# One of three weight sums of the up-projection formed by an accumulating transfer instead of a GpSimd addition

### What is the reference?

```python
def conv_ffn(h, w_up, conv_w, conv_b, w_down):
    u = h @ w_up                      # (256, 2048) @ (2048, 11264)
    ch = u.shape[-1]
    u = lax.conv_general_dilated(u, conv_w[:, None, :], window_strides=(1,),
                                 padding=((CONV_W - 1, 0),),
                                 dimension_numbers=('NWC', 'WIO', 'NWC'),
                                 feature_group_count=ch) + conv_b
    a, g = jnp.split(u, 2, axis=-1)
    return (a * jax.nn.gelu(g)) @ w_down
```

### What was edited?

For the stage named in `MOVED`, B12 + B22 is formed by a transfer from B22 to B12, both in the ring slot in SBUF, that adds to its destination. GpSimd issues it after the drain that follows s1, and TensorE waits for its semaphore before the fifth product. Each transfer covers 128 partitions x 8 rows x 512 B, 512 KB. Two semaphores of the first block become one, with the waits' counts added up.

```diff
+        MOVED = ("up2",)
...
             group_ready(eng, name, u, g)
             eng.tensor_tensor(s1, B11, B12, ALU.add)
             eng.drain()
+            if name in MOVED:
+                eng.dma_start(B12, B22, accum_op=ALU.add).then_inc(sem("weights_moved_together"), 16)
             eng.tensor_tensor(s2, s1, B22, ALU.add)
-            eng.tensor_tensor(B12, B12, B22, ALU.add)
+            if name not in MOVED:
+                eng.tensor_tensor(B12, B12, B22, ALU.add)
             eng.drain()
             eng.tensor_tensor(s4, s2, B21, ALU.add).then_inc(sem(f"weights_summed_by_{SUMMED_BY[name]}"), 1)
...
+                    if n == 4 and name in MOVED:
+                        pe.wait_ge(sem("weights_moved_together"), 16 * (u + 1))
                     for j in range(pairs):
...
-            pool.dma_start(arena[:, 4096:4096 + 512], row_of("lora", 0)).then_inc(sem("lora_loaded"), 16)
-            pool.dma_start(rw["gl"], row_of("lora", 1)).then_inc(sem("lora_loaded"), 16)
+            pool.dma_start(arena[:, 4096:4096 + 512], row_of("lora", 0)).then_inc(sem("rw1_constants_in"), 16)
+            pool.dma_start(rw["gl"], row_of("lora", 1)).then_inc(sem("rw1_constants_in"), 16)
...
-            dve.wait_ge(sem("lora_loaded"), 32)
+            dve.wait_ge(sem("rw1_constants_in"), 32)
...
-            pool.dma_start(inv_M, l_units).then_inc(sem("inverse_moved"), 16)
+            pool.dma_start(inv_M, l_units).then_inc(sem("rw1_constants_in"), 16)
...
-            dve.wait_ge(sem("inverse_moved"), 16)
+            dve.wait_ge(sem("rw1_constants_in"), 48)
```

### Where does the old version spend its time?

One profiled execution on the slowest core, in us unless ns is written; L12 is line 12 of the kernel. 1 busy time (PEld: TensorE's weight loads), 2 busy tenths in 40 slices (PEclk: granted clock), 3 DMA queues, 4 the chain that ended last, 5 costly groups with the idle time before them and its releaser, 6 DMA issues.

```text
span 3849.2 us, 67389 instructions
## 1 busy us (share of the span) xinstructions
PE 3729.7 (97%) x29050; PEld 3506.3 (91%) x29050; DVE 1886.3 (49%) x3284; ACT 590.1 (15%) x1321; POOL 1380.1 (36%) x799
## 2 busy tenths in 40 slices
PE   9999999999999999999999999999898999999997
PEld 7888888889989999999999998878696899999997
DVE  2444426572334623111125547471633788888655
ACT  0333311111110111000000000131602211111001
POOL 0000000045546774777760000000350677775000
PEclk9999999999999999999999999999999999999999
DMA  6565665456664553444444554436342344444452
GB/s 258 196 231 211 219 238 189 175 181 225 209 206 173 222 187 144 160 169 176 165 159 162 173 203 164 169 121 171 125 165 109 133 159 172 176 162 162 163 177 84
DMA packets 124442, 677.61 MB, mean 176 GB/s; under 512 B 32208, under 2 KB 38608, under 8 KB 93808
## 3 DMA queue, kind: packets, MB, share of 16 engines
q1 hardware_dynamic: 88784, 584.37, 42.5%
q0 software_dynamic: 11824, 43.00, 3.8%
q10 hardware_dynamic: 23536, 45.92, 3.3%
HBM read 619.99 MB, written 53.25 MB: 175 GB/s over the span
## 4 chain that ended last, share of the span: by engine, by line
PE 91%; DVE 4%; ACT 1%; DVEq 1%; issue 1%; DMA 0%; ACTq 0%; SPq 0%; POOL 0%
PE product_bank L583 56%; PE product_bank L644 25%; PE product_bank L411 2%; PE product_bank L889 1%; PE mixer_bank L1587 0%; PE mixer_bank L1601 0%; PE mixer_bank L1418 0%; DVE arena L1449 0%; PE mixer_bank L800 0%; DVE yT L1446 0%; DVE yT L1161 0%; PE mixer_bank L2644 0%; PE mixer_bank L1410 0%; PE mixer_bank L2678 0%; ACT xT L1116 0%
## 5 line engine op out<-in xcount | busy, mean ns | idle before, releaser
L644 PE MATMUL product_bank<-hT,weight_ring 128*128 128x256 f32 x2752 | 608.6, 380 | 2.5 <-ACT out_stage L683 1.7
L644 PEld LDWEIGHTS product_bank<-hT,weight_ring 128*128 128x128 f32 x2752 | 522.1, 191 | 76.0 <-issue 4.5
L583 PE MATMUL product_bank<-hT,weight_ring 128*128 128x128 f32 x4128 | 518.7, 277 | 12.4 <-DVE out_stage L624 8.4
L583 PEld LDWEIGHTS product_bank<-hT,weight_ring 128*128 128x128 f32 x4128 | 490.0, 193 | 16.8 <-DVE out_stage L624 9.0
L583 PE MATMUL product_bank<-arena,weight_ring 128*128 128x128 f32 x3360 | 419.7, 275 | 1.4 <-DVE hT L624 1.4
L583 PEld LDWEIGHTS product_bank<-arena,weight_ring 128*128 128x128 f32 x3360 | 397.1, 192 | 3.6 <-DVE hT L624 1.6
L618 DVE TENSOR_TENSOR arena<-product_bank,arena 128x128 f32<-128x128 f32 x125 | 36.3, 291 | 640.7 <-PE product_bank L583 639.8
L550 POOL TENSOR_TENSOR arena<-weight_ring 128x1024 f32<-128x1024 f32 x87 | 207.1, 2380 | 353.0 <-PE product_bank L583 277.7
L553 POOL TENSOR_TENSOR weight_ring<-weight_ring 128x1024 f32<-128x1024 f32 (+1 forms) x155 | 331.2, 2137 | 0.0
L3111 DVE SCALAR_TENSOR_TENSOR arena<-arena 128x256 f32<-128x256 f32 x176 | 322.2, 1869 | 14.4 <-ACT arena L3076 11.1
L583 PE MATMUL product_bank<-xT,weight_ring 128*128 128x128 f32 x2144 | 273.9, 277 | 10.4 <-ACT xT L1116 10.4
(11 more groups left out here) (580 smaller groups left out, 5317.4 us busy)
## 6 DMA issues: line engine op xcount, KB each, us to landing
weight_ring<-in_weights SPq DMA_DIRECT2D x212, 2048.0 KB, 8.0
weight_ring<-in_weights SPq DMA_DIRECT2D x132, 512.0 KB, 5.7
weight_ring<-in_weights SPq DMA_DIRECT2D x64, 384.0 KB, 5.7
units<-out_stage ACTq DMA_DIRECT2D x87, 256.0 KB, 7.8
rwkv_keep<-arena ACTq DMA_DIRECT2D x16, 1282.0 KB, 6.1
arena<-units POOLq DMA_DIRECT2D x47, 256.0 KB, 4.5
arena<-rwkv_keep SPq DMA_DIRECT2D x8, 1280.0 KB, 12.0
arena<-units SPq DMA_DIRECT2D x27, 256.0 KB, 8.6
```

The source lines that it names most:

```text
L583: mm = pe.matmul(bank[:, at * P:at * P + P], lhs[:, j, :], rhs[:, j, :], start=g == 0 and n in (0, 3) and j == 0, stop=g == n_groups - 1 a ...
L644: mm = pe.matmul(psg[b][:, half * T:half * T + T], lhs, rhs, start=k == 0, stop=k == 15)
```

### What were the times without the change?

| what | value |
| --- | --- |
| time, median of 3 runs | 3845.78 us (3845.76 to 3848.34) |
| span of the profiled execution | 3849.2 us |
| TensorE busy | 3729.7 us, 97% of the span |
| GpSimd busy | 1380.1 us, 36% |
| VectorE busy | 1886.3 us, 49% |
| share of TensorE in the chain that ended last | 91%, of it 56% of the span at L583 |
| GpSimd additions at L553, whole kernel | 155, 331.2 us |
| software (GpSimd) DMA queue | 11824 packets, 43.00 MB, 3.8% of 16 engines |

### What happened to the run time?

Slower: a run takes 0.91% more time than it did.

The changed kernel takes 3885.22 us (median of 4 runs, 3877.32 to 3885.68) against 3847.06 us of the kernel before (4 runs, 3845.76 to 3851.34). The medians are 38.2 us apart; the ratio of the runs is 1.0091, 95% interval 1.0079 to 1.0103, that is slower by about 35 us.

What follows compares the result with a forecast made beforehand. It took TensorE to bound the up-projection at 12.51 us a unit: gain near 0 from the dropped addition, transfer hidden, at most 1 or 2 us over the stage for added waits. Predicted 3847 us, range 3841 to 3955.

Steps and rivals of the forecast that it cites:

- likeliest case: Whole kernel: time within 0.2% of the kernel before, chance 0.57; predicted time 3847 us.
- TensorE bounds the stage: Up-projection, 44 units: TensorE busy for all 100 of 100 us at full clock; a unit takes 12.51 us.
- taking an addition off GpSimd buys nothing: Up-projection: one 2.54 us GpSimd addition a unit goes, but is off the path; gain near 0.
- about 17 us of latency are covered: Up-projection: transfer issued near 3300.5 us, result wanted by TensorE's fifth product at 3317.54, about 17 us of latency covered.
- the DMA engines keep up: Up-projection: weights 5.75 us a unit plus transfer 4.7 us make 10.4 us, under 12.51, so the transfer hides.
- The way to a slower time that was named: Up-projection: accumulation also reads its destination, transfer takes 9.3 us, DMA-bound unit 15.1 us, kernel about 3953 us.
- the chance of 0.38 for a slower kernel: Whole kernel: slower than before by over 0.2%, chance 0.38.
- the merged semaphores change nothing: First block's two semaphores merged into one: same counts and same order, so no effect on time.

### Why was the prediction wrong in its likeliest case?

The main cause: a GpSimd drain that stands behind a GpSimd-issued transfer waits until that transfer has landed. The change put the transfer between the two drains of each unit's sums, and so made the last sum, s4, wait for 7.7 us of transfer. GpSimd idled 3.88 us a unit there. Its sums, which took 9.84 us of a unit of 12.51 before and left it 2.67 us of waiting for TensorE, became a row of 13.1 us, longer than TensorE's unit, although an addition of 2.54 us was gone. With the transfer moved behind the second drain, and nothing else changed, the kernel took 3850.83 us, the same as before (ratio 1.000, 0.999 to 1.0009); with the transfer left in place and that drain taken out (s4 then leaves out B22), 3849.29 us.

- That TensorE bounds the stage, and that taking an addition off GpSimd buys nothing, was right. With the transfer behind the drain the time is that of the kernel before, and GpSimd waits 3.1 us a unit for TensorE again, for 2.67 us before.
- That about 17 us of latency are covered, from the issue to the fifth product, was right as far as it goes (17.0 us in the trace), and it is the step that failed. It followed the transfer only to the consumer that waits on its semaphore, TensorE's fifth product, which indeed never waited for it. GpSimd's own drain comes 3.9 us after the issue and waits for the landing. The deadline that counts is that one: s1 2.36, the gap 0.55, the landing 7.7, the gap 0.15 and s4 2.35 make 13.1 us in a row on GpSimd, against TensorE's 12.51. Measured were 13.35 us a unit, with a few waits for TensorE in between. (13.35 - 12.51) x 40 is 34 us, the loss.
- That the DMA engines keep up, with 4.7 us for the transfer and 5.75 for the weights, 10.4 of 12.51, was right, and the size was good. The trace of the changed kernel has 4.2 and 5.9 us. With the transfer behind the drain the engines were busy for 0.84 of 12.51 us, 10.5 us.
- The way to a slower time that was named, a doubled transfer that makes the DMA engines the bound at 15.1 us a unit, did not happen: with the transfer placed behind the drain, the DMA engines were busy 0.84 of the time and TensorE stayed full. The range held the measured time by luck: its upper part, like the chance of 0.38 for a slower kernel, rested on this mechanism, the only one named, and another one acted.
- That the merged semaphores change nothing: nothing in the trace speaks against it. GpSimd's load of the convolution's weights, which opens the stage, is issued at 2995.73 us after and 2996.32 before, so no time was lost up to there; the merge was not run alone.
- The transfer's time from issue to landing was never put into the sum, only its share of the engines. A landing of under 7 us keeps GpSimd's row within TensorE's unit: in the 15 of 42 units where it took 7.33 us or less TensorE did not wait for s4, in the 27 where it took 7.54 us or more it did. The one transfer that met no other traffic landed in 6.4 us. As an estimate from these figures, 2.36 + 0.55 + 6.4 + 0.17 + 2.35 = 11.8 us, the drain would not have cost time without the weight loads; by that estimate it took both, the drain that waits and the traffic that made the landing 7.7 us. No run left the traffic out.

The Trainium skill's page "DMA: Bandwidth & Descriptors" (Anatomy of one DMA — SWDGE (gpsimd) path) puts a transfer issued by GpSimd at 2.0 us plus its bytes by 436 GB/s. As an estimate from that page, 512 KB would land in 3.2 us, before s2 ends, and the drain would have cost nothing. The trace does not agree: the shortest landing of these transfers is 6.4 us, also that of the one without other traffic.

### What carries over to other kernels?

When a transfer replaces an instruction of an engine, list not only who waits on the transfer's semaphore but every drain and wait that follows it on the engine that issues it. On GpSimd, issue a transfer behind a drain rather than ahead of it, where the time to the next drain is longer than the landing and its consumer is still served; that alone took the 35 us back here. And work taken off an engine that already waits for the bottleneck has a best case of zero, so only its side effects are left to decide.

### What did the runs show of the hardware that was not expected?

- GpSimd's drain covers its transfers, not only its arithmetic. The sum behind the drain started 0.17 to 0.18 us after the landing in 44 of 44 accumulations, with landings from 6.4 to 10.8 us, and 0.16 to 0.17 us after it in 40 of 40 plain loads of 1 MB in 128 rows, with landings from 5.2 to 9.2 us. With the transfer issued behind the drain, the next s2 started 9.6 us after the issue, past a landing of 6.4 us, and the time was that of the kernel before.
- Issue to landing was long beside the moving itself. For the transfer issued at 3305.08 us the DMA view shows no packet of the software queue before 3308 us, and then 163, 357, 360 and 160 packets in the four microseconds to 3312. From 3305 to 3308 the weight load's packets filled the engines (99.5%, 97.4% and 109.8% by the packets' own times, which can overlap). Without any other traffic, for the transfer issued at 2999.58 us, the first packet came some 2 us after the issue, the packets moved for some 4 us, and the landing took 6.4 us. Issued behind the second drain, 5.5 us after the start of its unit's s1 in place of 2.9, the transfer landed in 6.4 us at the median beside the weight loads too; for the one issued at 3311.07 us there, the weights' packets were nearly all through 1 us later.
- Issuing 1024 rows of an accumulation within SBUF took 1.55 us on GpSimd, for 0.57 us for 128 rows of a plain load. The record of GpSimd's addition behind the former was 2.98 us for 2.35; where two such additions followed each other without a drain they began 2.31 us apart, as before, so the longer record did not slow the row.
- VectorE's scalar-tensor-tensor of the convolution, both inputs in SBUF, took 1869 ns on average before and 1329 ns after, while GpSimd idled between its sums: the idle time of one engine was faster time on another, with no use here. Before, the 50 of 176 that met no GpSimd addition took 0.47 to 0.49 us, and the 42 that had one beside them all the way took 2.26 to 2.58 us; after, 131 of 176 met none, and took as little. The Trainium skill's page "SBUF — State Buffer" (SBUF: two separate sides) says that VectorE with two SBUF inputs and GpSimd lock each other out of a port pair that they share; the direction of these two means agrees with it.
